# Hybrid decoder layer on eight cores: norm of the first four row tiles in separate buffers, first modulation slices read by row blocks

## The diff under test

The first four slices of `w_ada` are read as four blocks of two row chunks with all 2048 columns, instead of four blocks of 512 columns with all eight row chunks; the four blocks are accumulated into one bank, and VectorE's additions come after the last block. Tiles 2 and 3 are normalised into the first two conv accumulators, which are not yet in use, and transposed into banks 2 and 3. TensorE's order becomes: blocks 0 to 2, transposes of the four tiles, block 3. Two small copies on GpSimd move from ahead of the first root to the first gate step.

```diff
@@ order_a
-    ln_group(0, 0, 3)
-    tk.now += 22
+    for t in range(GT):
+        for k in range(3):
+            tk.put(1, 2 * t + k, ("ln", t, 0, k))
+    for p in range(2):
+        tk.put(1, 10, ("ht", p, 0, 0))
+        tk.put(0, 12, ("ht", p, 0, 1))
+    tk.now += 13
@@ build_program
-        wst = [R3[:, i * 4096:(i + 1) * 4096].rearrange("p (k n) -> p k n", k=8) for i in range(4)]
+        wst = [R3[:, i * 4096:(i + 1) * 4096].rearrange("p (k n) -> p k n", k=2) for i in range(4)]
+        def xn_of(t):
+
+            return ACC[t % 2].bitcast(BF16) if t in (2, 3) else XN[t % 2]
+
+        def turned(p, side):
+
+            return pbanks[2 + side].bitcast(BF16) if p == 1 else ptbs[side]
@@ pe_program
+            def ada_first(kp):
+
+                pe.wait_ge(wst_in[kp], 16)
+                for fb in range(16):
+                    for k in range(2):
+                        i = pe.matmul(pbanks[0][:, fb:fb + 1], lhsT=wst[kp][:, k, fb * 128:(fb + 1) * 128], rhs=cactb[:, 2 * kp + k:2 * kp + k + 1],
+                                      start=(kp == 0 and fb == 0 and k == 0), stop=(kp == 3 and k == 1), skip_group_check=True)
+                i.then_inc(ring_pe, 1)
+
             pe.wait_ge(cact_dve, 13)
-            for j in range(4):
-                if j >= 2:
-                    pe.wait_ge(ada_dve, ada_after[j - 2])
-                ada(j, pbanks[j % 2])
+            for kp in range(3):
+                ada_first(kp)
...
                     pe.wait_ge(ln_act, 4 * idx + 4)
-                    t_free(T0_USE, T0_USE.index(("ht", idx)), True)
-                    t_free(T1_USE, T1_USE.index(("ht", idx)), False)
+                    if idx != 1:
+                        t_free(T0_USE, T0_USE.index(("ht", idx)), True)
+                        t_free(T1_USE, T1_USE.index(("ht", idx)), False)
                     for a in range(2):
                         for kc in range(8):
                             at = (kc % 4) * 256 + a * 128
-                            i = pe.transpose(ptbs[kc // 4][:, at:at + 128], XN[a][:, kc * 128:(kc + 1) * 128], ident)
+                            i = pe.transpose(turned(idx, kc // 4)[:, at:at + 128], xn_of(2 * idx + a)[:, kc * 128:(kc + 1) * 128], ident)
                     i.then_inc(ht_pe, 1)
+                    if idx == 1:
+                        ada_first(3)
@@ act_program
-                    sc, xn = SCOL[idx % 4], XN[idx % 2]
+                    sc, xn = SCOL[idx % 4], xn_of(idx)
                     if step == 0:
                         x_landed(act, idx)
-                        if idx >= 2:
+                        if idx >= 4:
                             act.wait_ge(ht_pe, idx // 2)
@@ dve_program
-                dve.wait_ge(ring_pe, j + 1 if j < 4 else ring_done("ada", j, 0))
+                dve.wait_ge(ring_pe, 4 if j < 4 else ring_done("ada", j, 0))
...
-                ada(j, pbanks[j % 2])
+                ada(j, pbanks[0][:, 4 * j:4 * j + 4])
@@ pool_program
-                pool.dma_start(out=wst[j], in_=wada_d[:, :, j * 512:(j + 1) * 512]).then_inc(wst_in[j], 16)
+                pool.dma_start(out=wst[j], in_=wada_d[:, 2 * j:2 * j + 2, 0:2048]).then_inc(wst_in[j], 16)
...
-            pool.wait_ge(const_in[4], 16)
-            pool.tensor_copy(out=bias8[:, 0:4], in_=dtb).then_inc(coef_pool, 1)
-            pool.wait_ge(cact_dve, 1)
-            pool.tensor_copy(out=coef8[:, 0:4], in_=negA).then_inc(coef_pool, 1)
-            pool.wait_ge(coef_pool, 7)
+            pool.wait_ge(coef_pool, 5)
...
                     if step == 0:
+                        if idx == 0:
+                            pool.wait_ge(const_in[4], 16)
+                            pool.tensor_copy(out=bias8[:, 0:4], in_=dtb).then_inc(coef_pool, 1)
+                            pool.wait_ge(cact_dve, 1)
+                            pool.tensor_copy(out=coef8[:, 0:4], in_=negA).then_inc(coef_pool, 1)
+                            pool.wait_ge(coef_pool, 7)
```

More of the change, by code:

```diff
@@ L311 @@
 ACC_USER = {n: key for key, n in ACC_USE.items()}
-T0_USE = [(_s[0], _s[1]) for _s in OA if (_s[0] == "ht" and _s[3] == 0) or (_s[0] == "dn" and _s[3] == 24) or (_s[0] == "lnb" and _s[3] == 7 and _s[1] % 2 == 0)]
-T1_USE = [(_s[0], _s[1]) for _s in OA if (_s[0] == "ht" and _s[3] == 0) or (_s[0] == "dn" and _s[3] == 2) or (_s[0] == "lnb" and _s[3] == 7 and _s[1] % 2 == 0)]
+T0_USE = [(_s[0], _s[1]) for _s in OA if (_s[0] == "ht" and _s[3] == 0 and _s[1] != 1) or (_s[0] == "dn" and _s[3] == 24) or (_s[0] == "lnb" and _s[3] == 7 and _s[1] % 2 == 0)]
+T1_USE = [(_s[0], _s[1]) for _s in OA if (_s[0] == "ht" and _s[3] == 0 and _s[1] != 1) or (_s[0] == "dn" and _s[3] == 2) or (_s[0] == "lnb" and _s[3] == 7 and _s[1] % 2 == 0)]
 SM_AT = {}
@@ L657, in fill @@
                 if n - 2 < 4:
-                    pe.wait_ge(ada_dve, ada_after[n - 2])
+                    pe.wait_ge(ada_dve, ada_after[3])
                     return pbanks[n % 2]
@@ L675, in ada @@
             def ada(j, ps):
[L676 to L680, removed]
+                stg = wst2[j % 2]
+                pe.wait_ge(wst2_in[j % 2], 16 * (j // 2 - 1))
                 if j // 2 in (2, 5):
@@ L981, in act_program @@
                     for kc in range(4):
-                        act.activation(out=hTs[g][:, kc, idx % 2 * 256:(idx % 2 + 1) * 256], in_=ptbs[0][:, kc * 256:(kc + 1) * 256], func=AF.Identity,
+                        act.activation(out=hTs[g][:, kc, idx % 2 * 256:(idx % 2 + 1) * 256], in_=turned(idx, 0)[:, kc * 256:(kc + 1) * 256], func=AF.Identity,
                                        bias=modc[:, 1, kc:kc + 1], scale=modc[:, 0, kc:kc + 1]).then_inc(hT_act, 1)
@@ L1198, in dve_program @@
                     for kc in range(4, 8):
-                        dve.tensor_scalar(out=hTs[g][:, kc, idx % 2 * 256:(idx % 2 + 1) * 256], in0=ptbs[1][:, (kc - 4) * 256:(kc - 3) * 256],
+                        dve.tensor_scalar(out=hTs[g][:, kc, idx % 2 * 256:(idx % 2 + 1) * 256], in0=turned(idx, 1)[:, (kc - 4) * 256:(kc - 3) * 256],
                                           scalar1=modc[:, 0, kc:kc + 1], scalar2=modc[:, 1, kc:kc + 1], op0=ALU.mult, op1=ALU.add).then_inc(hT_dve, 1)
```

## The computation

```python
c_act = jax.nn.silu(c)
mod = (c_act @ w_ada[l] + b_ada[l])[:, None, :]
sh_m, sc_m, g_m, sh_f, sc_f, g_f = jnp.split(mod, 6, axis=-1)
h = rmsnorm(x, pre_mix_norm_w[l]) * (1.0 + sc_m) + sh_m
y = token_mixer(h, w_in[l], ...)      # h @ w_in, gated DeltaNet, short conv, @ w_out
x = x + g_m * rmsnorm(y, post_mix_norm_w[l])
h = rmsnorm(x, pre_ffn_norm_w[l]) * (1.0 + sc_f) + sh_f
y = jnp.square(jax.nn.relu(h @ w_ff1[l])) @ w_ff2[l]
x = x + g_f * rmsnorm(y, post_ffn_norm_w[l])
```

## Where the time went without the edit

| what | value |
|---|---|
| median of 3 timed runs | 1121.75 us (1120.97 to 1128.86) |
| profiled execution, its own time | 1122.38 us |
| its span, slowest core | 1120.8 us (cores 1108.5 to 1120.8) |
| busy share of TensorE matmul, VectorE, ScalarE, GpSimd | 80%, 52%, 46%, 15% |
| chain that ended last: TensorE, issue, ScalarE, DMA, VectorE | 56%, 11%, 10%, 9%, 9% |
| the chain's DMA by source | `w_ff` 4%, `w_ada` 4%, `w_out` 2% |
| mean DMA busy share, the first five 28-us slices | 0.9, 0.9, 0.9, 0.9, 0.4 (in tenths, rounded down) |

### Profiler output for the unedited kernel

The page is one execution under the profiler, slowest core; times in us unless marked ns, Lnnn a source line. Parts: engine busy times, 40 slices in busy tenths (PEclk is TensorE's granted clock), DMA queues, the critical chain, the costliest instruction groups (busy, mean ns, idle before and its releaser), DMA issues.

```text
span 1120.8 us, 21597 instructions; the slowest of 8 cores (1108.5 to 1120.8 us)
## 1 busy us (share of the span) xinstructions
PE 901.8 (80%) x7024; PEld 573.4 (51%) x7024; DVE 588.0 (52%) x1030; ACT 512.8 (46%) x1115; POOL 173.3 (15%) x401
## 2 busy tenths in 40 slices
PE   0165787877778987788776985999999999999996
PEld 0132455544445554455542653666666666666663
DVE  1058488765886788776763331434343433434332
ACT  0366577745677576666753322232323323242311
POOL 5133222312121111221113100000000000000000
PEclk9998799898999999999997997999999999999999
DMA  9999456545001000083006996202010100101000
GB/s 162 180 178 160 67 109 85 59 67 85 20 21 38 2 2 1 1 114 40 1 1 73 165 158 93 75 1 77 1 65 11 58 20 30 47 19 58 1 38 38
DMA packets 45323, 67.89 MB, mean 61 GB/s; under 512 B 4000, under 2 KB 33824, under 8 KB 45216
## 3 DMA queue, kind: packets, MB, share of 16 engines
q0 software_dynamic: 35424, 38.82, 26.4%
q1 hardware_dynamic: 9792, 27.70, 7.6%
HBM read 96.93 MB, written 8.39 MB: 94 GB/s over the span
## 4 chain that ended last, share of the span: by engine, by line
PE 56%; issue 11%; ACT 10%; DMA 9%; DVE 9%; POOL 3%; another core or an unknown queue 1%; DVEq 1%; ACTq 0%; POOLq 0%
PE pb L918 19%; PE pb L937 15%; PE pb L759 10%; DMA arena<-w_ff 4%; DMA arena<-w_ada 4%; PE pb L771 2%; DMA arena<-w_out 2%; ACT arena L955 1%; ACT arena L952 1%; DVE arena L1214 1%; ACT arena L999 1%; PE pb L855 1%; PE pb L859 1%; PE pb L846 1%
## 5 line engine op out<-in xcount | busy, mean ns | idle before, releaser
L759 PE MATMUL pb<-arena 128*128 128x512 bf16 x896 | 240.1, 398 | 35.3 <-ACT arena L999 23.6
L918 PE MATMUL pb<-arena 128*128 128x256 bf16 x2048 | 230.1, 273 | 15.6 <-DMA arena<-w_ff 13.9
L937 PE MATMUL pb<-arena 128*128 128x512 bf16 x1024 | 228.5, 379 | 0.5 <-DMA arena<-w_ff 0.5
L918 PEld LDWEIGHTS pb<-arena 128*128 128x128 bf16 x2048 | 200.8, 98 | 46.6 <-issue 16.3
L1101 ACT ACTIVATE arena<-pb 128x512 f32<-128x512 f32 x128 | 76.5, 597 | 274.1 <-PE pb L918 256.0
L1340 DVE TENSOR_TENSOR arena<-arena 128x512 bf16<-128x512 f32 x128 | 87.6, 691 | 191.5 <-ACT arena L1101 191.5
L937 PEld LDWEIGHTS pb<-arena 128*128 128x128 bf16 x1024 | 99.5, 98 | 111.7 <-issue 1.0
L759 PEld LDWEIGHTS pb<-arena 128*128 128x128 bf16 x896 | 81.8, 101 | 109.9 <-issue 56.3
L1214 DVE SCALAR_TENSOR_TENSOR arena<-arena 128x512 f32<-128x512 f32 x144 | 108.1, 759 | 33.5 <-ACT arena L999 23.7
L1385 POOL TENSOR_SCALAR arena<-arena 128x1 f32<-128x1 f32 x64 | 14.3, 223 | 511.5 <-ACT arena L952 211.1
L771 PE MATMUL pb<-arena 128*128 128x512 bf16 x256 | 67.7, 400 | 21.5 <-DVE arena L1263 9.0
(11 more groups left out here) (161 smaller groups left out, 1188.7 us busy)
## 6 DMA issues: line engine op xcount, KB each, us to landing
arena<-x SPq DMA_DIRECT2D x32, 512.0 KB, 4.3
arena<-w_ff POOLq DMA_DIRECT2D x16, 1024.0 KB, 40.3
arena<-w_ada POOLq DMA_DIRECT2D x12, 1024.0 KB, 16.9
out<-arena SPq DMA_DIRECT2D x16, 512.0 KB, 3.0
arena<-w_in POOLq DMA_DIRECT2D x7, 1024.0 KB, 76.5
arena<-w_out POOLq DMA_DIRECT2D x2, 1024.0 KB, 14.5
arena<-b_ada SPq DMA_DIRECT2D x4, 256.0 KB, 10.0
arena<-w_post SPq DMA_DIRECT2D x2, 256.0 KB, 12.9
```

The lines of the kernel that those rows point to most:

```text
L759: i = pe.matmul(ps, lhsT=lhsT, rhs=rhs, start=(kc == 0), stop=(kc == 7))
L918: i = pe.matmul(pbanks[n % 2][:, j * 256:(j + 1) * 256], lhsT=w[:, kc, c0:c0 + 128], rhs=yT[:, kc, g * 256:(g + 1) * 256], start=(kc == 0) ...
L937: i = pe.matmul(pbanks[2 + 2 * t + nh], lhsT=hidT[b % 2][:, f, t * 128:(t + 1) * 128], rhs=ff2_s[:, fc, nh * 512:(nh + 1) * 512], start=(f ...
```

## Forecast, written ahead of the run

The prediction took the start to be bound by the w_ada load, then by w_in's landing instead of the norm. Its terms, 2.3 + 1 - 0.3 = 3 us, carried to the end gave 1118.8 us, range 1112 to 1122.5.

## Timing with the edit

The kernel now needs 0.74% less time.

The changed kernel took 1114.16 us (median of 6 runs, 1113.31 to 1114.63), the kernel before 1121.53 us beside it. The ratio is 0.9926 with a 95% interval of 0.9899 to 0.9953: faster by 0.74%, some 8 us. Disturbed runs, in which one die ran at a lower clock, are left out of every comparison.

What follows compares the result with a forecast made beforehand.

Steps and rivals of the forecast that it cites:

- The sum behind the predicted 1118.8 us: Whole kernel: 2.3 us from q's earlier start plus 1 from a faster queue minus 0.3 for copies, 3 us gained.
- the first q product would then wait for its weights, w_in, and not for the norm: Start of the projections: q also needs the first slice of w_in, expected to land near 58.5 to 59 us.
- the gap: TensorE without projections while tiles 2 and 3 are normalised, transposed, written out; emptying it could start q 9.5 us earlier.
- only 2.3 us were to be had there: First q product: of 9.5 us possible, some 2.3 us remain because w_in lands late, unless the queue gets faster.
- the row blocks would make the queue 1 us faster: Load of w_ada: same bytes in longer pieces, DMA engines already full; gain 0 to 3 us, 1 likeliest.
- 50.5 us: Start of the gates after the last w_ada block's products, additions and two write-outs, with the norm already done.
- the two copies moved to the first gate step cost 0.3 us: GpSimd: two copies now stand ahead of the first gate step and cost some 0.3 us.
- the fixed order carries the gain to the end: Everything behind the start: the fixed order should carry the 3 us sum to the end, giving 1118.8 us.
- The strongest rival in the prediction: Row blocks spread worse over DMA engines, land some 5 us later, delaying w_in: about 1125 us; no separate chance given.

## Review

### Why the prediction was right in direction and too small

**The 0.74% (about 8 us) is the sum of two gains, and the prediction had only the first.** (1) The first q product, a projection that the rest of the mixer follows, starts 4.2 us sooner (60.3 to 56.1 us, mean of eight cores), because the modulation is there 4.5 us sooner and the norm of tiles 2 and 3 no longer follows it. (2) The feed-forward part waits less for its weights: 5.5 us in the mean against 9.5 and 10.9 us in two traces of before. By the traces the two are about equal: of the 9.7 us by which the mean of the eight cores' spans fell, 4.4 are the earlier start of the feed-forward part and 5.0 the shorter wait for w_ff. With the last slice of w_ff1, the weights of the first feed-forward product, loaded sooner, so that the first feed-forward product waits in neither kernel, the change was worth only 0.21% (2.4 us, give or take 3) instead of 0.74%; the second product then waited 2.9 and 2.1 us. So the shorter wait is half of the gain or more. The sum behind the predicted 1118.8 us has no term for the second gain; that the time still lies in the stated range of 1112 to 1122.5 us is in part luck.

**That the first q product would then wait for its weights, w_in, and not for the norm: right.** With the norm taken out of the gap and w_ada read in the old way, the gate projection came at 49.3 us and q stood for 6.1 us until w_in was in, at 56.4 us. With the row blocks and the old norm it came at 57.1 us, with the gates done at 56.7 us and w_in in at 56.6 us. Neither way can pass that landing, which fits that the two parts, 0.55% and 0.52% alone, made 0.74% together and not their sum.

**That only 2.3 us were to be had there, from 61.1 us to the landing of w_in near 58.5 to 59 us: mis-sized.** The 58.5 us for the landing of w_in came from the one core whose page is printed, and there it was a late one: the mean of the eight cores was 56.0 us. The term measured 4.2 us. A load's landing is to be read on all cores before it is used as a bound.

**That the row blocks would make the queue 1 us faster: the queue got its four slices 4.5 us sooner (43.0 to 38.5 us), but the next slice only 0.5 us (56.0 to 55.5).** The longer pieces took their time from the load of x beside them: on the slowest core x of tiles 0 and 1, in at 18.7 us before, was in at 29.7 us, and that of tiles 2 and 3 at 39.1 instead of 23.3 us. It is the row blocks that do this: in the mean of the cores the fourth tile of x was in at 38.9 to 40.3 us in the four traces with row blocks, and at 22.7 to 23.1 us in the four without. So the gates came at 54.4 us and not at 50.5 us on the slowest core, where the prediction took the tiles as long since normalised. The Trainium skill, page "DMA: Bandwidth & Descriptors", section "Queues, rings and completion order", says that a DMA engine takes turns between its queues packet by packet; by that rule a queue with larger packets gets more of the engine, and these landings agree: the GpSimd queue moved its 38.82 MB in 32352 packets instead of 35424.

**That the two copies moved to the first gate step cost 0.3 us: too low.** GpSimd's timeline of before (start us, us, engine, line, operation), then of the changed kernel:

```profile
108.12 0.18 POOL L1418 COPY arena<-arena 128x3 f32<-128x3 f32 x1 [3.90 <-ACT arena L995]
108.27 0.77 POOL L1438 TENSOR_TENSOR arena<-arena 128x32 f32<-128x32 f32 x1
```

```profile
103.43 0.18 POOL L1434 COPY arena<-arena 128x3 f32<-128x3 f32 x1 [3.91 <-ACT arena L1015]
103.55 0.72 POOL L1453 COPY arena<-arena 128x4 f32<-128x4 f32 x1
104.22 0.18 POOL L1455 COPY arena<-arena 128x4 f32<-128x4 f32 x1
104.60 0.70 POOL L1460 TENSOR_TENSOR arena<-arena 128x32 f32<-128x32 f32 x1 [0.21 <-POOL arena L1455]
```

From the copy ahead to the first gate operation it is 0.15 us before and 1.17 us after: the two copies cost 1.0 us, and they stand on the chain that ended last.

**That the fixed order carries the gain to the end: right for the mixer, wrong behind it.** The first feed-forward product came 4.3 us sooner, as the first q product did. With ScalarE held up until q started at 61.5 us, 5.4 us later, the changed kernel's first feed-forward product came 6.0 us later and its time fell back to 0.9988 of before. But the sum had no term for the wait for w_ff, 13.9 us on the slowest core of before, where w_ff made 4% of the chain that ended last. That is the step that failed: a load that ends a wait behind the change was taken as moving along with the work, and its duration was not constant.

**Why that load took less time is shown in part.** From the first w_ff packet behind the mixer to the landing of the last slice of w_ff1 it took 77.8 and 79.8 us in two traces of before, 73.5 us in the changed kernel, and 75.1 to 75.9 us with the row blocks alone, with the norm alone and with ScalarE held up. It goes with the distance of adjacent cores: the load is 1.04 us shorter for each us that the two are apart, from 79.5 us for two in step (24 pairs, correlation -0.86; other pairings -0.22 to -0.52). By that line the mean distance of 5.2 us in the changed kernel against 1.3 us before makes 4 us, of the 4.3 to 6.3 us measured. Two cores of the changed kernel that were 0.4 us apart took 76.3 us each, two that were 7.7 us apart 70.4 and 72.7 us. The Trainium skill, page "HBM Reference", section "Specifications (TRN2)", says that the two cores of a domain share its bandwidth; the pairs here agree, if adjacent numbers share a domain. This is a correlation over traces; no run set the distance, so that it causes the shorter load is not shown. What stays open is why the pairs of the changed kernel were further apart (0.4 to 7.7 us) than those of before (0.2 to 3.4 us). It is not the earlier start alone, since the held-up kernel, starting as late as before, still waited only 7.2 us.

The strongest rival in the prediction, that the row blocks land later, did not come about: the last of them landed 4.5 us sooner.

### What to carry to other kernels

Before a gain at the start is carried to the end one for one, look for every wait on a load behind it; each is a term of its own, and moving one load of w_ff1 ahead of two that are needed later was worth 0.90% here, about as much as the whole change. After such a move, look at the next product too: a part of the wait came back there. Where two fixes run into the same landing, measure each alone: here either one brought nearly all of the start. A bound taken from a load is to be read on all cores, not on the one that the page prints.

### What the runs showed of the hardware

- A DMA queue with longer pieces took from its neighbour: with w_ada in pieces of 2048 instead of 512 columns, the slowest of x's first four loads landed 32.3 us after issue instead of 16.8 us on the slowest core, while w_in, behind both, moved by 0.5 us.
- A load took longer on adjacent cores that read at the same time: some 79.5 us for two in step and some 72 us for two 7 to 8 us apart, 10% less, by a correlation over 24 pairs; no run set the distance.
